# A sliding-window attention whose second query block turns one merged square of probabilities instead of two

### What does this kernel compute?

```python
dist = q_pos[:, :, None] - k_pos[:, None, :]
band_ok = (dist >= 0) & (dist < WINDOW) & (k_pos[:, None, :] >= FRONT_PAD)   # WINDOW = 128
bias_band = jnp.where(band_ok, -slopes * alibi_d, NEG_INF)
s_band = s_band + bias_band
s_meta = jnp.where(meta_ok, s_meta, NEG_INF)
logits = jnp.concatenate([s_band, s_meta, sink], axis=-1)
probs = jax.nn.softmax(logits, axis=-1)
out = p_band @ vv + p_meta @ v_meta
```

### What was edited?

VectorE adds a minimum: the biased scores of the second query block against the first and the second key block, of which each position has at most one that is not masked, become one 128x128 square in place. ScalarE's exponential and GpSimd's normalising cover 144 columns of it instead of 272. TensorE turns that one square instead of two blocks, and ScalarE copies two turned blocks. GpSimd then cuts the turned square into the two triangles with two `affine_select` operations per head, and the product with the values waits for these (`pT_cut`) and no longer for the copy. The turns of the meta columns take as many columns as are used (64 or 16 instead of 128), and the second layer leaves out the turn and the copy of `v_meta`.

```diff
--- before.py
+++ after.py
@@ -364,6 +364,8 @@
         p_ready = sem("p_ready")
         pT_done = sem("pT_done")
         pT_ready = sem("pT_ready")
+        pT_cut = sem("pT_cut")
+        banded = sem("banded")
         o_done = sem("o_done")
         o_meta_done = sem("o_meta_done")
         o_meta_ready = sem("o_meta_ready")
@@ -844,11 +846,13 @@
                 for j in range(2):
                     for b, blk in enumerate((B1, B2)):
                         pe.transpose(pT_bank[:, b * KV_DIM + j * P:b * KV_DIM + (j + 1) * P], vT[:, j, blk], ident[:, :])
-                for j in range(2):
-                    pe.transpose(pTm_bank[:, j * P:(j + 1) * P], vT[:, j, 0:P], ident[:, :])
+                if meta_queries(l):
+                    for j in range(2):
+                        pe.transpose(pTm_bank[0:META, j * P:(j + 1) * P], vT[:, j, 0:META], ident[:, :])
                 pe.wait_ge(v_spread, l + 1)
                 for j in range(2):
-                    last = pe.transpose(pTm_bank[:, KV_DIM + j * P:KV_DIM + (j + 1) * P], vT_pair[:, j, :], ident[:, :])
+                    last = pe.transpose(pTm_bank[0:4 * META, KV_DIM + j * P:KV_DIM + (j + 1) * P], vT_pair[:, j, 0:4 * META],
+                                        ident[:, :])
                 last.then_inc(v_turned, 1)
 
             def rows(i):
@@ -878,12 +882,11 @@
                     pe.wait_ge(pT_ready, l * HEADS + i)
                 s = s_buf[:, i % 3, :]
                 pe.transpose(pT_bank[:, 0:P], s[:, T + META:BAND], ident[:, :])
-                pe.transpose(pT_bank[:, P:2 * P], s[:, META:META + P], ident[:, :])
-                last = pe.transpose(pT_bank[:, 2 * P:3 * P], s[:, META + P:T], ident[:, :])
+                last = pe.transpose(pT_bank[:, P:2 * P], s[:, META:META + P], ident[:, :])
                 if i % 2 == 1:
 
                     c = i // 2 % 2 * P
-                    last = pe.transpose(pTm_bank[:, 0:P], p_meta[:, c:c + P], ident[:, :])
+                    last = pe.transpose(pTm_bank[0:4 * META, 0:P], p_meta[:, c:c + 4 * META], ident[:, :])
                 last.then_inc(pT_done, 1)
 
             def attend_meta(l):
@@ -900,7 +903,7 @@
             def attend(n, l):
 
                 pair = (2 * n, 2 * n + 1)
-                pe.wait_ge(pT_ready, l * HEADS + pair[1] + 1)
+                pe.wait_ge(pT_cut, l * HEADS + pair[1] + 1)
                 if n == 0:
                     pe.wait_ge(v_ready, 2 * l + 2)
                 else:
@@ -1189,7 +1192,8 @@
             def exps(i, l):
                 act.wait_ge(biased, l * HEADS + i + 1)
                 s, st = s_buf[:, i % 3, :], stats[:, i % 3, :]
-                act.activation(s[:, 0:T], s[:, 0:T], ACT.Exp, scale=-1.0, bias=st[:, 2:3], accum_out=st[:, 4:5])
+                both = s[:, 0:META + P]
+                act.activation(both, both, ACT.Exp, scale=-1.0, bias=st[:, 2:3], accum_out=st[:, 4:5])
                 act.activation(s[:, T:BAND], s[:, T:BAND], ACT.Exp, scale=-1.0, bias=st[:, 3:4], accum_out=st[:, 5:6])
 
                 act.activation(st[:, 6:8], st[:, 2:4], ACT.Exp, bias=sink_cur[:, i:i + 1]).then_inc(exp_done, 1)
@@ -1198,7 +1202,7 @@
                 act.wait_ge(pT_done, l * HEADS + i + 1)
                 if i >= 2:
                     act.wait_ge(o_done, l * KD + i // 2)
-                last = act.activation(pT[:, i % 2, :], pT_bank[:, 0:3 * P], ACT.Copy)
+                last = act.activation(pT[:, i % 2, 0:2 * P], pT_bank[:, 0:2 * P], ACT.Copy)
                 if i % 2 == 1:
                     if i == 1:
                         act.wait_ge(consts, l + 2)
@@ -1272,9 +1276,11 @@
                 act.wait_ge(v_turned, l + 1)
                 act.activation(v_tok[:, :, :], pT_bank[:, :].rearrange("p (b c) -> p b c", b=2), ACT.Copy
                                ).then_inc(v_ready, 1)
-                act.activation(v_pair[:, :, :], pTm_bank[0:4 * META, KV_DIM:2 * KV_DIM].rearrange("p (j c) -> p j c", j=2),
-                               ACT.Copy)
-                act.activation(v_meta[:, :], pTm_bank[0:META, 0:KV_DIM], ACT.Copy).then_inc(v_ready, 1)
+                last = act.activation(v_pair[:, :, :], pTm_bank[0:4 * META, KV_DIM:2 * KV_DIM].rearrange(
+                    "p (j c) -> p j c", j=2), ACT.Copy)
+                if meta_queries(l):
+                    last = act.activation(v_meta[:, :], pTm_bank[0:META, 0:KV_DIM], ACT.Copy)
+                last.then_inc(v_ready, 1)
                 for u in range(46, 49):
                     split_hi(u, l)
                 if meta_queries(l):
@@ -1685,7 +1691,10 @@
                     last = dve.tensor_tensor_reduce(out=s[:, keys], in0=score_bank[i % 2][:, keys], in1=minus_distance[:, keys],
                                                     scale=-slopes()[head_at(i)], scalar=minus_sink[:, i:i + 1], op0=ALU.add,
                                                     op1=ALU.min, accum_out=st[:, 2 + b:3 + b])
-                last.then_inc(biased, 1)
+                    if b == 0:
+                        last.then_inc(banded, 1)
+                dve.wait_ge(banded, n)
+                dve.tensor_tensor(s[:, META:META + P], s[:, META:META + P], s[:, META + P:T], ALU.min).then_inc(biased, 1)
 
             def invert_sum(i, l):
                 st = stats[:, i % 3, :]
@@ -1997,13 +2006,22 @@
             def normalise(i, l):
                 s, st = s_buf[:, i % 3, :], stats[:, i % 3, :]
                 pool.wait_ge(inv_ready, l * HEADS + i + 1)
-                for b, keys in ((1, s[:, 0:T]), (0, s[:, T:BAND])):
+                for b, keys in ((1, s[:, 0:META + P]), (0, s[:, T:BAND])):
 
                     inv = st[:, 1 - b:2 - b]
                     n, c = keys.shape[1] - META, i // 2 % 2 * P + (2 * b + i % 2) * META
                     pool.tensor_tensor(p_meta[:, c:c + META], keys[:, 0:META], inv.to_broadcast([P, META]), ALU.mult)
                     last = pool.tensor_tensor(keys[:, META:], keys[:, META:], inv.to_broadcast([P, n]), ALU.mult)
                 last.then_inc(p_ready, 1)
+
+            def cut_triangles(i, l):
+
+                pool.wait_ge(pT_ready, l * HEADS + i + 1)
+                before, own = pT[:, i % 2, P:2 * P], pT[:, i % 2, 2 * P:3 * P]
+                pool.affine_select(out=own, in_=before, compare_op=ALU.is_ge, fill=0.0, base=0, pattern=[[1, P]],
+                                   channel_multiplier=-1)
+                pool.affine_select(out=before, in_=before, compare_op=ALU.is_ge, fill=0.0, base=-1, pattern=[[-1, P]],
+                                   channel_multiplier=1).then_inc(pT_cut, 1)
 
             for l in range(DEPTH):
                 ffn(0, l)
@@ -2021,8 +2039,14 @@
                         if c >= 1:
                             pool.wait_ge(mixed_ready, l * GROUPS + c)
                         window(c, l)
+                    if c >= 1:
+                        cut_triangles(2 * c - 2, l)
                     normalise(2 * c, l)
                     normalise(2 * c + 1, l)
+                    if c >= 1:
+                        cut_triangles(2 * c - 1, l)
+                cut_triangles(HEADS - 2, l)
+                cut_triangles(HEADS - 1, l)
                 for m in range(KD):
                     pool.wait_ge(tile_read, l * TILES + T_AP + m + 1 + TR0)
                     pool.tensor_tensor(gates[:, m, :], gates[:, m, :], gates[:, KD + m, :], ALU.add
```

### What does the profiler show before the change?

The page is one execution under the profiler, slowest core; times in us unless marked ns, Lnnn a source line. Parts: engine busy times, 40 slices in busy tenths (PEclk is TensorE's granted clock), DMA queues, the critical chain, the costliest instruction groups (busy, mean ns, idle before and its releaser), DMA issues.

```text
span 1170.2 us, 23880 instructions
## 1 busy us (share of the span) xinstructions
PE 1160.6 (99%) x9269; PEld 1133.2 (97%) x9269; DVE 734.0 (63%) x1145; ACT 554.6 (47%) x818; POOL 430.2 (37%) x486
## 2 busy tenths in 40 slices
PE   9999999999999999999999999999999999999997
PEld 8999999999999999999999999999999999999986
DVE  7655546968566865544586555459676668755542
ACT  7433335637554643333554333355376546543441
POOL 1945500007211286541109645000073122965500
PEclk9999999999999999999999999999999999999999
DMA  8854458372365365535646553573733753654540
GB/s 289 265 180 157 148 176 235 116 233 80 91 178 183 109 207 182 176 122 182 210 131 203 185 165 125 189 227 118 251 92 91 197 164 121 221 198 161 192 168 36
DMA packets 197934, 197.58 MB, mean 169 GB/s; under 512 B 4448, under 2 KB 191200, under 8 KB 197856
## 3 DMA queue, kind: packets, MB, share of 16 engines
q1 hardware_dynamic: 197712, 196.44, 53.3%
q10 hardware_dynamic: 144, 0.05, 0.0%
HBM read 195.43 MB, written 1.05 MB: 168 GB/s over the span
## 4 chain that ended last, share of the span: by engine, by line
PE 92%; issue 3%; DVE 2%; ACT 1%; DMA 0%; POOL 0%; SPq 0%; DVEq 0%; ACTq 0%; POOLq 0%
PE bank L563 27%; PE bank L565 27%; PE bank L564 27%; PE bank L826 2%; PE bank L828 2%; PE bank L827 2%; DVE w_lo L1347 1%; PE bank L915 1%; PE bank L910 1%; PE bank L869 1%; PE bank L599 1%; PE bank L598 1%; PE bank L880 1%; PE bank L626 0%; PE bank L872 0%
## 5 line engine op out<-in xcount | busy, mean ns | idle before, releaser
L563 PE MATMUL bank<-x_hi,w_hi 128*128 128x272 f32 (+1 forms) x1991 | 573.3, 288 | 0.8 <-DVE w_lo L1756 0.7
L565 PE MATMUL bank<-x_hi,w_lo 128*128 128x272 f32 (+1 forms) x1991 | 567.4, 285 | 0.0
L564 PE MATMUL bank<-x_lo,w_hi 128*128 128x272 f32 (+1 forms) x1991 | 566.3, 284 | 0.0
L1027 ACT ACTIVATE w_hi<-raw 128x2048 fp32r<-128x2048 f32 (+3 forms) x201 | 339.1, 1693 | 403.1 <-PE bank L565 383.5
L1347 DVE TENSOR_TENSOR w_lo<-raw,w_hi 128x2048 fp32r<-128x2048 f32 (+3 forms) x203 | 421.4, 2081 | 142.5 <-ACT w_hi L1027 142.2
L563 PEld LDWEIGHTS bank<-x_hi,w_hi 128*128 128x128 f32 x1991 | 374.9, 188 | 2.0 <-issue 1.2
L564 PEld LDWEIGHTS bank<-x_lo,w_hi 128*128 128x128 f32 x1991 | 375.6, 189 | 0.3
L565 PEld LDWEIGHTS bank<-x_hi,w_lo 128*128 128x128 f32 x1991 | 374.9, 188 | 0.0
L1968 POOL TENSOR_TENSOR hid_hi<-silu,up_r 128x272 f32 x88 | 142.1, 1615 | 149.3 <-DVE up_r L1543 143.2
L565 PE MATMUL bank<-hid_hi,w_lo 128*128 128x272 f32 x528 | 151.3, 287 | 0.0
L563 PE MATMUL bank<-hid_hi,w_hi 128*128 128x272 f32 x528 | 151.3, 287 | 0.0
(11 more groups left out here) (219 smaller groups left out, 1323.4 us busy)
## 6 DMA issues: line engine op xcount, KB each, us to landing
raw<-in_ffn_w_in SPq DMA_DIRECT2D x84, 1024.0 KB, 5.1
raw<-in_w_in SPq DMA_DIRECT2D x24, 1024.0 KB, 5.6
raw<-in_ffn_w_out SPq DMA_DIRECT2D x24, 768.0 KB, 4.2
raw<-in_ffn_w_out SPq DMA_DIRECT2D x24, 640.0 KB, 3.9
raw<-in_ffn_w_out SPq DMA_DIRECT2D x10, 1024.0 KB, 5.0
raw<-in_w_in SPq DMA_DIRECT2D x16, 512.0 KB, 5.4
raw<-in_w_attn_proj SPq DMA_DIRECT2D x32, 256.0 KB, 4.5
raw<-in_w_o SPq DMA_DIRECT2D x8, 1024.0 KB, 5.5
```

Source lines behind the costliest of these rows:

```text
L563: pe.matmul(ps[:, t0:T], w[0], a_hi[:, t0:T], start=start, stop=False)
L564: pe.matmul(ps[:, t0:T], w[0], a_lo[:, t0:T], start=False, stop=False)
L565: return pe.matmul(ps[:, t0:T], w[1], a_hi[:, t0:T], start=False, stop=stop)
L1027: last = act.activation(hi, w, ACT.Copy)
```

### What were the times without the change?

| what | value |
|---|---|
| time, median of 3 | 1171.9 us |
| time of the profiled execution | 1172.02 us |
| its span | 1170.2 us |
| TensorE busy | 1160.6 us, 99% |
| VectorE busy | 734.0 us, 63% |
| ScalarE busy | 554.6 us, 47% |
| GpSimd busy | 430.2 us, 37% |
| granted TensorE clock | 0.998 of full speed |
| share of the chain that ended last: TensorE, issue, VectorE, ScalarE | 92%, 3%, 2%, 1% |

### What happened to the run time?

Change in run time: +0.92%.

| what | before | after |
|---|---|---|
| median, four runs each | 1172.09 us | 1183.96 us |
| ratio, 95% interval | | 1.0092 [1.008, 1.0105] |
| profiled execution, its span | 1172.02 us, 1170.2 us | 1184.31 us, 1182.6 us |
| mean granted TensorE clock of the profiled execution | 0.998 | 0.996 |

A forecast was written before the change was run, and what follows sets the result against it. The prediction took TensorE to bound the kernel: 3.5 us from 32 dropped turns and 0.2 us from two meta turns made 3.7 us less, with added work on other engines free, so 1168.2 us, range 1167.0 to 1170.8.

The forecast's parts named there:

- TensorE bounds the stage, so a turn taken away comes off the end.: TensorE, busy in 99% of the span and 92% of the chain: an instruction taken from it should shorten the kernel.
- TensorE saves 32 turns of a 128x128 block at 0.11 us, and two more: 3.7 us.: 16 turns dropped in each of two layers, 3.5 us; two turns of meta values in the second layer, 0.2 us.
- The minimum on VectorE costs nothing.: A 128x128 minimum per head on VectorE, some 0.25 us, partly against gaps of over 1 us: free while done in time.
- The cut takes 0.6 us a head.: Two triangle cuts per head on GpSimd, priced from a 128x128 cut of 0.29 us.
- The cut is in time either way.: Cut of a pair's second head: ends near 311.1 us, or 312.7 if held up by VectorE's split; needed near 313.
- The strongest way to the other side: GpSimd held up longer, TensorE waits about 0.5 us in 14 steps: 7 us, net 1175 us; chance of slower 0.07.

### Why was the prediction wrong?

The main cause: the change has GpSimd cut each turned square into its two triangles (two `affine_select` operations a head) before TensorE's product with the values can use it, and the cut of a pair's second head stands in GpSimd's list behind the normalising of a later head, which waits for a late reciprocal from VectorE and then runs beside VectorE's weight split. So the cut comes up to 5 us after its data, and TensorE waits for it six times (twice in the first layer, four times in the second), 10.8 us in all. Two of these waits are followed by 3.4 us each at 1.2 GHz. With the cut moved ahead of that one normalising, and nothing else changed, the kernel took 1168.94 us against 1173.03 us before, where the change as made had taken 1183.96 against 1172.09.

- *TensorE bounds the stage, so a turn taken away comes off the end.* Right. In a kernel that leaves the cuts out, and so has the square unparted, TensorE's fewer turns brought 1168.74 us against 1173.03 us.
- *TensorE saves 32 turns of a 128x128 block at 0.11 us, and two more: 3.7 us.* Right in size. The spans fell by 3.4 us without the cuts and by 3.1 us with the cuts moved forward (1170.2 to 1166.8 and 1167.1 us); the medians fell by 4.3 and 4.1 us, with intervals from 2 to 5 us. So the distance between the starts was the right price, not the listed 0.27 us, by which it would have been over 8 us, but the runs don't fix it to a tenth.
- *The minimum on VectorE costs nothing.* It took 0.28 to 0.44 us against the 0.25 us estimated. No run takes it out by itself, but it was in all the kernels that came out faster, and with the cuts left out TensorE's waits in all were 3.4 us against 3.3 us before.
- *The cut takes 0.6 us a head.* Right where nothing holds it up: 0.29 us for each of two operations. Held up beside a split, one of them took 2.37 us.
- *The cut is in time either way.* This step failed, in two places. First, the prediction read its slack from one step of the loop over the pairs, at 309 to 315 us of the kernel before, where the split has 1024 columns and takes 1.23 us, and took it for all of them. The steps of 265 to 301 us have splits of 2048 columns, 2.3 to 2.7 us long, which follow the reciprocal within 0.5 to 2 us; five of the six waits arose in steps like these. The kernel before shows it (rows below this list): the reciprocal ended at 273.9 us, the split began at 274.4 us, and GpSimd's normalising was held beside it and done only at 277.5 us, while TensorE took the pair to be cut at 274.36 us. With 0.5 us for a cut behind that normalising, this is an estimate of 3.7 us of wait, and 3.84 us were measured. It could be read beforehand. Second, even in the step that was read, the time of need was put too late, near 313 us by an estimate. The product's own row, the last one below, has 311.67 us, so a cut held up until 312.7 us, which the prediction called in time, would have been a microsecond late. The sixth wait, 0.82 us, came in a step of this kind.
- *The strongest way to the other side: GpSimd held up beside a weight split, TensorE waiting 0.5 us in each of 14 steps, 1175 us, with a chance of 0.07 for slower.* The way was part of the right one. What it lacked is the place in GpSimd's list behind a normalising that waits for a late reciprocal. What came was six waits, of 3.84, 2.35, 2.44, 1.13, 0.82 and 0.23 us, and on top of them the lower clock, which the sum did not have.

The kernel before: VectorE, GpSimd and TensorE at the first of the places where the changed kernel waits, and TensorE at the time of need of the step that the prediction read:

```profile
273.76 0.17 DVE L1696 RECIPROCAL stats<-stats 128x2 f32<-128x2 f32 x1
274.40 2.66 DVE L1347 TENSOR_TENSOR w_lo<-raw,w_hi 128x2048 fp32r<-128x2048 f32 x1
...
274.87 2.26 POOL L2004 TENSOR_TENSOR acc<-s,stats 128x16 f32<-128x16 f32 x1
...
274.36 0.65 PE L910 MATMUL bank<-pT,v_tok 128*64 128x256 f32 x4
...
311.67 0.65 PE L910 MATMUL bank<-pT,v_tok 128*64 128x256 f32 x4
```

The account closes: 12.1 us of waits (as the weight loads have them) and 2 x 1.7 us of lower clock are 15.5 us, which is the difference of the spans with the cut behind and ahead of the normalising, 1182.6 - 1167.1; less the gain of 3.1 us, this is the 12.4 us by which the span grew.

What stays open is how much of the waits is the hold-up on GpSimd and how much VectorE's own late list. Four of the six waits have a GpSimd operation held beside a split just ahead of them. By the rows these lost 2.06, 2.08, 2.05 and 0.99 us, the last more than the 0.82 us of its wait: some 7 of the 10.8 us, an estimate. The other two, of 1.13 and 0.23 us, have none, so there the place behind the late normalising is enough by itself. With the cut ahead of that normalising a product of the normalising was still held and took 2.46 us, and TensorE did not wait for it. No run parts the two: cutting the split to 16 columns, with the low parts of the other columns left out, brought the time to 1169.91 us but takes away both; doing the split in four pieces (1188.08 us) only spread the hold-up.

### What carries over to other kernels?

Work moved off the bounding engine is free only if it also stands at the right place in the other engine's list. Here the same cuts lost 15 us behind one normalising and nothing ahead of it. So ask what the instruction ahead of it waits for, and put what the bounding engine needs next ahead of what it needs a step later. Check the slack in every step of a loop whose steps differ, above all in those with the longest operations beside it, and read the time of need from the waiting instruction's own row. Count a wait of some microseconds on TensorE with what the clock may cost after it.

### What did the runs show of the hardware?

- GpSimd operations beside VectorE's subtraction of two SBUF tensors ended only 0.2 to 0.3 us after it: 0.40 became 2.46 us, 0.29 became 2.37 us. With the VectorE operation cut into four pieces, each of four short GpSimd operations beside it lost 0.44 to 0.45 us, and VectorE's work grew from 2.29 to 2.92 us (2.50 us with GpSimd idle).
- The granted clock stayed at 2.4 GHz through TensorE's idle time of 3.84 us and fell to 1.2 GHz at 278.2 us, about when work resumed; after an idle time of 2.35 us that ended at 300.7 us it fell at 302.1 us, and after one of 2.44 us in the second layer it did not fall. In the kernel with the split in four pieces it fell at 277.9 us, within an idle time of 4.80 us.
